# A hybrid Mamba-2 and Conformer layer: the prefix's 20 projection strips are taken ahead of all main columns

**Profiler page.** The page is one execution under the profiler, slowest core; times in us unless marked ns, Lnnn a source line. Parts: engine busy times, 40 slices in busy tenths (PEclk is TensorE's granted clock), DMA queues, the critical chain, the costliest instruction groups (busy, mean ns, idle before and its releaser), DMA issues.

```text
span 2670.8 us, 40983 instructions; the slowest of 8 cores (2656.3 to 2670.8 us)
## 1 busy us (share of the span) xinstructions
PE 2409.0 (90%) x15764; PEld 1491.3 (56%) x15764; DVE 1259.5 (47%) x1581; ACT 813.9 (30%) x1512; POOL 658.4 (25%) x760
## 2 busy tenths in 40 slices
PE   2599999899999999988779995999999999999991
PEld 0256666565556655554446663666656666665660
DVE  2645566645555465447753336444431144444114
ACT  2455444322222222225520002444420044443110
POOL 0000000455554555537311211111100111110330
PEclk9699999999999999988989997999999999999995
DMA  7813222334344344312335552444434444443437
GB/s 158 214 26 51 37 40 34 71 90 77 81 98 72 84 78 89 83 28 48 52 70 112 107 103 51 74 74 74 74 51 76 74 81 74 74 74 55 68 63 134
DMA packets 98335, 205.33 MB, mean 77 GB/s; under 512 B 25504, under 2 KB 46112, under 8 KB 98080
## 3 DMA queue, kind: packets, MB, share of 16 engines
q0 software_dynamic: 39312, 125.54, 28.8%
q1 hardware_dynamic: 58832, 77.18, 11.7%
HBM read 298.56 MB, written 33.04 MB: 124 GB/s over the span
## 4 chain that ended last, share of the span: by engine, by line
PE 84%; DVE 8%; issue 3%; DMA 2%; ACT 2%; SPq 0%; POOL 0%; DVEq 0%; ACTq 0%; POOLq 0%
PE pb L423 55%; PE pb L616 9%; PE pb L702 6%; PE pb L708 6%; DMA prm_s<-prm 1%; DVE arena L983 1%; DMA arena<-xT 1%; DVE arena L1196 1%; PE pb L556 1%; DVE arena L1259 1%; DVE arena L1228 1%; PE pb L553 1%; PE pb L589 1%; PE pb L593 1%; DVE arena L1175 1%
## 5 line engine op out<-in xcount | busy, mean ns | idle before, releaser
L423 PE MATMUL pb<-arena,wsl 128*128 128x363 bf16 (+5 forms) x10080 | 1615.2, 322 | 72.6 <-ACT work L886 33.9
L423 PEld LDWEIGHTS pb<-arena,wsl 128*128 128x128 bf16 x10080 | 988.8, 99 | 671.6 <-issue 115.9
L1027 DVE SCALAR_TENSOR_TENSOR work<-work,prm_s 128x1120 f32<-128x1120 bf16 (+2 forms) x304 | 416.5, 1370 | 497.0 <-ACT work L945 336.9
L616 PE MATMUL pb<-arena,work 128*128 128x342 bf16 (+1 forms) x1984 | 249.4, 284 | 5.5 <-DVE work L1125 5.5
L616 PEld LDWEIGHTS pb<-arena,work 128*128 128x128 bf16 x1984 | 163.2, 98 | 85.8 <-issue 11.9
L934 ACT CAST work<-pb 128x364 bf16<-128x364 f32 (+1 forms) x172 | 79.4, 463 | 349.1 <-PE pb L423 310.2
L708 PE MATMUL pb<-arena,wsl 128*128 128x363 bf16 (+1 forms) x1008 | 174.2, 322 | 10.4 <-DVE arena L1244 10.4
L702 PE MATMUL pb<-arena,wsl 128*128 128x363 bf16 (+1 forms) x1056 | 179.4, 319 | 0.0
L1251 DVE TENSOR_TENSOR arena<-arena,pb 128x363 f32<-128x363 f32 (+1 forms) x96 | 51.2, 533 | 269.4 <-PE pb L708 269.4
L1277 POOL DMA_DIRECT2D wsl<-w_up x86 | 45.5, 529 | 516.5 <-PE pb L423 496.8
L708 PEld LDWEIGHTS pb<-arena,wsl 128*128 128x128 bf16 x1008 | 99.5, 99 | 69.2 <-issue 12.5
(11 more groups left out here) (202 smaller groups left out, 2293.4 us busy)
## 6 DMA issues: line engine op xcount, KB each, us to landing
wsl<-w_up POOLq DMA_DIRECT2D x86, 512.0 KB, 6.3
wsl<-w_in POOLq DMA_DIRECT2D x72, 512.0 KB, 7.5
wsl<-w_down POOLq DMA_DIRECT2D x48, 352.0 KB, 5.1
work<-st_ssm SPq DMA_DIRECT2D x64, 256.0 KB, 3.6
o_sssm<-work SPq DMA_DIRECT2D x64, 256.0 KB, 2.6
wsl<-w_out POOLq DMA_DIRECT2D x32, 512.0 KB, 6.6
arena<-xT SPq DMA_DIRECT2D x16, 545.0 KB, 3.9
arena<-xT SPq DMA_DIRECT2D x8, 726.0 KB, 10.2
```

What stands on the lines that cost most here:

```text
L423: x = pe.matmul(pb[bank][:, 0:n], lhsT=w[:, k, :], rhs=rhs(k), start=(first and k == 0), stop=(last and k == nk - 1))
L616: x = pe.matmul(out, lhsT=diag[:, i, :], rhs=rhs, start=(i == 0), stop=(i == 30))
L1027: x = dve.scalar_tensor_tensor(out=dst[:, 0:n], in0=src[:, i:i + n], scalar=w[:, i:i + 1], in1=dst[:, 0:n], op0=ALU.mult, op1=ALU.add)
```

**Starting point.**

| what | value |
|---|---|
| median of 3 runs | 2666.97 us (2666.11 to 2961.32) |
| profiled execution | 2672.14 us, its slowest core's span 2670.8 us |
| TensorE busy | 2409.0 us, 90% of the span |
| VectorE busy, ScalarE busy | 1259.5 us (47%), 813.9 us (30%) |
| chain that ended last | TensorE 84%, VectorE 8%, issue 3%, DMA 2%, ScalarE 2% |
| DMA, mean of the span | 77 GB/s |
| weight strip of w_in, issue to landing | 512 KB, 7.5 us |

**Reference program.**

```python
h = rmsnorm(x, norm_mix_w)
proj = h @ w_in                                   # z | x,B,C | dt | cf_a | cf_g
xbc = silu(causal_dwconv(xbc, ssd_buf0, w4, b4))  # 4 taps, 3072 channels
dt = softplus(dt + dt_bias)
y, ssm = ssd_scan(x, dt, -exp(a_log), B, C, h0)   # recurrent over the sequence
```

**Modification.** The x tiles are cut smaller: six of 170 to 171 columns for the prefix and five of 224 for the main columns, in three buffers. The first four prefix strips (B) are multiplied tile by tile as the prefix is normalised. Then the other 16 prefix strips run, and after five of them one main tile is squared, summed and normalised among them. The main columns' dt and their 24 strips follow. The 20 weight strips of the prefix are thus read a second time for the main columns. There are four weight slots, not five, and the first weight load waits for the second x tile. The square root and VectorE's reciprocal give way to ScalarE's exp(-0.5 ln(v)). The dt tables are made in two parts, and the copy `o_cf_old` is issued later.

```diff
-NSLOT = 5
+NSLOT = 4
 NH0 = 3
 ORDER = list(range(16, 24)) + list(range(16))
+NXS, XSW = 3, 224
...
-NORM_TILES = [("p", a, n) for a, n in PREFIX_TILES] + [("m", a, n) for a, n in main_tiles(0)]
+NORM_TILES = [("p", a + i * ((n + 1) // 2), (n + 1 - i) // 2) for a, n in PREFIX_TILES for i in range(2)] + [("m", a, 224) for a in range(0, TM, 224)]
+NPN = 6
+NNT = len(NORM_TILES)
+NPS = 20
+MAIN_AT = (0, 3, 6, 9, 12)
...
+ORDER_P = ORDER[:4] + ORDER[8:]
+UNITS = [("pre", 16 + _s, 0, 16) for _s in ORDER_P]
...
+    order = []
+    for t in range(3):
+        order += [("xp", s, t) for s in ORDER_P[:4]] + [("dt", t)]
+    order += [("xp", s, t) for s in range(NK) for t in range(3)]
+    order += [("dt", j) for j in range(3, 6)]
+    order += [("xm", s, t) for s in ORDER for t in range(3)]
...
+        def prefix_tile(s, t):
+            c0, n = PREFIX_TILES[t]
+            unit = ("pre", 16 + s, 0, 16)
+            w = weights(unit)
+            take(BANK[("xp", s, t)], act_wrote, ("xp", s, t))
+            wait_h("p", c0 + n)
+            gemm(("xp", s, t), n, w, lambda k: hTp[:, k, c0:c0 + n], NK, *([("w", UNIT[unit])] if t == 2 else []))
+
+        def main_strip(s):
+            unit = ("in", 16 + s, 0, 16)
+            w = weights(unit)
             for t, (c0, n) in enumerate(XT):
                 take(BANK[("xm", s, t)], act_wrote, ("xm", s, t))
-                gemm(("xm", s, t), n, w, lambda k: hTm[:, k, c0:c0 + n], NK, *([wkey] if t == 2 else []))
-                if n_ == 0 and t == 1:
-                    dt_turn()
-            if n_ == 1:
-                dt_sums()
-            if s < 20:
-                if back is not None and back < 16:
-                    prefix_state(back)
-                back = s
-            elif s == 20:
-                prefix_turn(back)
-                back = None
+                wait_h("m", c0 + n)
+                gemm(("xm", s, t), n, w, lambda k: hTm[:, k, c0:c0 + n], NK, *([("w", UNIT[unit])] if t == 2 else []))
+
...
+        stat(0)
+        stat(1)
+        for t in range(3):
+            for i in range(4):
+                prefix_tile(16 + i, t)
+                if t < 2 and i in (0, 1 + t):
+                    stat(2 + 2 * t + min(i, 1))
+            dt_tile(t)
+        for s in range(NK):
+            prefix_tile(s, 0)
+            if s in (1, 2):
+                prefix_turn(15 + 2 * s)
+            prefix_tile(s, 1)
+            prefix_tile(s, 2)
+            if s > 2:
+                prefix_state(s - 3)
+            prefix_turn(16 + 2 * s if s < 2 else s - 2)
+            if s == 0:
+                dt_turn_p()
+            if s == 1:
+                dt_sums_p()
+            if s - 1 in MAIN_AT:
+                stat(NPN + MAIN_AT.index(s - 1))
+        for j in range(3, 6):
+            dt_tile(j)
+        prefix_state(13)
+        prefix_turn(14)
+        main_strip(16)
+        prefix_state(14)
         prefix_turn(15)
+        dt_turn_m()
+        main_strip(17)
         prefix_state(15)
+        dt_sums_m()
+        for s in ORDER[2:]:
+            main_strip(s)
...
+            act.activation(out=r, in_=pb[4 + j % 2][:, 0:n], func=AF.Ln, scale=1.0 / D, bias=epsb[:, 0:1]).then_inc(*act_wrote.post(("ln0", j)))
+            E.wait_ge(act_wrote, ("ln0", j))
+            act.activation(out=r, in_=r, func=AF.Exp, scale=-0.5).then_inc(*act_wrote.post(("r0", j)))
...
+        square(0)
+        root0(0)
+        E.wait_ge(prm_in, 0)
+        act.activation(out=A_bc, in_=A_bc, func=AF.Exp).then_inc(*act_wrote.post("A"))
+        square(1)
+        root0(1)
+        for t in range(2):
+            for i in range(4):
+                prefix_copy(16 + i, t)
+                if i in (0, 1 + t):
+                    square(2 + 2 * t + min(i, 1))
+                    root0(2 + 2 * t + min(i, 1))
+            dt_out(t)
+        for s in range(16, 20):
+            prefix_copy(s, 2)
+            if s < 18:
+                prefix_tap(s)
+        dt_out(2)
+        softplus("softplus_p", 2, 0, NP)
+        for s in (16, 17):
+            prefix_silu(s)
+            prefix_tap(s + 2)
+        for s in range(NK):
+            prefix_copy(s, 0)
+            if s in (1, 2):
+                prefix_out(15 + 2 * s)
+            if s == 0:
+                prefix_silu(18)
+            prefix_copy(s, 1)
+            if s > 0:
+                prefix_silu(s - 1)
+            prefix_copy(s, 2)
+            prefix_tap(s)
+            if s == 0:
+                prefix_silu(19)
+            if s < 2:
+                prefix_out(16 + 2 * s)
+            if s == 1:
+                wpre_exp()
+            if s - 1 in MAIN_AT:
+                root0(NPN + MAIN_AT.index(s - 1))
+            if s in MAIN_AT:
+                square(NPN + MAIN_AT.index(s))
+        prefix_silu(15)
+        for j in range(3, 6):
+            dt_out(j)
+        softplus("softplus_m", 5, NP, NP + NW)
+        for n_, s in enumerate(ORDER):
+            main_copies(n_, s)
+            main_tap(n_, s)
+            if n_ > 0:
+                silu_main(n_ - 1)
...
+        normalise(0)
+        normalise(1)
+        E.wait_ge(cm_in, 0)
+        dve.tensor_copy(out=cmb[:, 0:512], in_=cm[:, 0:512]).then_inc(*dve_wrote.post("consts"))
         E.wait_ge(act_wrote, "A")
         dve.tensor_scalar(out=A_bc, in0=A_bc, scalar1=-1.0, scalar2=None, op0=ALU.mult).then_inc(*dve_wrote.post("A"))
-
-        for j, (kind, a, n) in enumerate(NORM_TILES):
-            r = rst0[j % 2][:, 0:n]
-            dst = hTp if kind == "p" else hTm
-            E.wait_ge(act_wrote, ("sd0", j))
-            dve.reciprocal(out=r, in_=r).then_inc(*dve_wrote.post(("r0", j)))
-            E.wait_ge(dve_wrote, ("r0", j))
-            for k in range(NK):
-                x = dve.scalar_tensor_tensor(out=dst[:, k, a:a + n], in0=xst[j % 2][:, k, 0:n], scalar=pn[:, k, 0:1], in1=r, op0=ALU.mult, op1=ALU.mult)
-            x.then_inc(*dve_wrote.post(("h", j)))
-
-        def dt_tables():
+        for j in range(2, NPN):
+            normalise(j)
...
+        for s in range(16, 20):
+            prefix_taps(s)
+        for s in range(NK):
+            if s > 2:
+                prefix_h(s - 3)
+            if s > 1:
+                prefix_x(s - 2)
+            prefix_taps(s)
+            if s == 0:
+                dt_tables_p()
+            if s == 1:
+                dt_tables_p2()
+            if s - 1 in MAIN_AT:
+                normalise(NPN + MAIN_AT.index(s - 1))
+        prefix_h(13)
+        prefix_x(14)
+        main_taps(0)
+        prefix_h(14)
         prefix_x(15)
+        dt_tables_m()
+        main_taps(1)
         prefix_h(15)
+        dt_tables_m2()
+        for n_ in range(2, 24):
+            main_taps(n_)
...
         pool.dma_start(out=wdt.rearrange("p k c -> p (k c)"), in_=w_dt).then_inc(*wdt_in.post(0))
-        loads(2)
+        for q in range(4):
+            E.wait_ge(x_in[1][q], 1)
+        loads(NSLOT)
+        E.wait_ge(x_in[2][3], 5)
         pool.dma_start(out=hist_x.rearrange("p s f -> p (s f)"), in_=st_x).then_inc(*histx_in.post(0))
-        loads(NSLOT)
+        loads(NPS + NSLOT)
...
         x_tile(0)
         sp.dma_start(out=prm[:, :], in_=prm_d).then_inc(*prm_in.post(0))
-        for j in range(1, 6):
+        x_tile(1)
+        x_tile(2)
+        sp.dma_start(out=cm[:, :], in_=c_m).then_inc(*cm_in.post(0))
+        for j in range(3, NNT):
             x_tile(j)
```

More of the change, by code:

```diff
@@ L92, with normed @@
 PREFIX_TILES = [(a, b - a) for a, b in zip(PB, PB[1:])]
-NORM_TILES = [("p", a, n) for a, n in PREFIX_TILES] + [("m", a, n) for a, n in main_tiles(0)]
+NORM_TILES = [("p", a + i * ((n + 1) // 2), (n + 1 - i) // 2) for a, n in PREFIX_TILES for i in range(2)] + [("m", a, 224) for a in range(0, TM, 224)]
[3 more added lines that the diff above has]
+MAIN_AT = (0, 3, 6, 9, 12)
+def normed(kind, end):
+    return max(j for j, (k, a, n) in enumerate(NORM_TILES) if k == kind and a < end)
 XT, WT, YT = main_tiles(X0), main_tiles(W0), main_tiles(HALO)
-UNITS = []
+ORDER_P = ORDER[:4] + ORDER[8:]
+UNITS = [("pre", 16 + _s, 0, 16) for _s in ORDER_P]
 for _s in ORDER:
@@ L205, in build_program @@
     gv = arena[:, b0:b0 + KH * NY].rearrange("p (k t) -> p k t", k=KH)
-    xst = [arena[:, d0 + i * 2 * NK * 394:d0 + (i + 1) * 2 * NK * 394].bitcast(F32).rearrange("p (k t) -> p k t", k=NK) for i in range(2)]
+    xst = [arena[:, d0 + i * 2 * NK * XSW:d0 + (i + 1) * 2 * NK * XSW].bitcast(F32).rearrange("p (k t) -> p k t", k=NK) for i in range(NXS)]
+    dtf = arena[:, d0 + NXS * 2 * NK * XSW:d0 + NXS * 2 * NK * XSW + 2 * (NP + NW)].bitcast(F32)
+    assert d0 + NXS * 2 * NK * XSW + 2 * (NP + NW) <= b0
     def xc(s):
@@ L236, in build_program @@
     A_bc = prm[:, 1092:1124]
-    sq0 = RE.take(NK * 394, BF16).rearrange("p (k t) -> p k t", k=NK)
-    rst0 = [RF.take(394) for _ in range(2)]
+    RF.take(11264 // 4)
+    rst0 = [RF.take(XSW)]
+    RE.take(8192 // 4)
+    sq0 = RE.take(NK * XSW, BF16).rearrange("p (k t) -> p k t", k=NK)
```

(71 more changed lines are left out.)

174 lines of the change are left out of this document (61 added, 113 removed).

**Forecast.** TensorE was taken as the limit once its operands are there, starving before. Early prefix strips 76 us, minus 15 for main sums and dt, plus 8 for the last prefix state, minus 6 for stalls: 63 us, so 2604 us, range 2580 to 2630.

**Outcome.** Faster: a run takes 1.6% less time than it did.

The kernel after takes 2628.24 us (median of 4 runs, 2625.91 to 2714.84) against 2667.14 us before: 39 us less between the medians, and a ratio of 0.9842 with a 95% interval of 0.9822 to 0.9862, so 1.6% faster. Ratios here compare undisturbed runs alone: in some runs of every kernel the cores of one die show a lower granted clock and the time is some per cent longer, as in the 2714.84 us here.

A forecast was written before the change was run, and what follows sets the result against it.

The forecast's parts named there:

- What bounds the head: Head of the projection: TensorE starves until its first projection matmul at 136.84 us; prefix strips can fill that time.
- First four strips done at 80 us, 8 us more for the next weights: Projection head: first four prefix strips end at 80 us instead of 164, plus 8 for next weights: 76 us won.
- The main columns' sums of squares and dt rows, 15 us that would now stand inside the dense stretch: Projection: about 15 us of TensorE work no longer lies ahead of 137 us but in the dense stretch: minus 15.
- Short stalls of 6 us in the prefix strips: Prefix strips: ScalarE is busy for near 7 of TensorE's 8 us per strip, so short stalls: minus 6 us.
- The last prefix state under main strips, 8 us won: End of the projection: the 6.54 us wait at 491 us goes, with 1 to 3 us beside it: plus 8.
- The way to a slower kernel, weights at twice the rate that choke the DMA: Prefix strips: weights and main x choke the DMA, 16 strips wait 5 us each, 80 us lost: 2684 us; slower 0.04.

The follow-up runs named there:

- the early copy: The kernel after, with the copy o_cf_old issued right behind the last x tile, not behind the 13th o_x store: 2634.36 us, ratio 0.9854.

**Why the forecast was right in direction and too large.**

The prediction was 2604 us, with a range of 2580 to 2630 us and 0.62 for faster by over 2%. Measured were 2628.24 us, just inside the range, and 1.6% faster, so the likelier of the two outcomes did not come. Forecast were 63 us of gain, measured 39.

**What bounds the head: right.** It said that TensorE starves while x is loaded and normalised, and that prefix strips can fill that time. The first projection matmul moved from 136.84 to 29.83 us, and in the first 100 us TensorE was busy for 66.5 us instead of 33.9. This, TensorE working through the head instead of waiting, is the main cause of the 39 us. Part of it is the quicker head by itself: with the new loading and normalising under the old order of strips the kernel took 2654.72 us (ratio 0.9939), some 16 of the 39 us; the rest came with the new order. By the start of the scan stage it is 23.3 us for the head and 26.4 for the order, or 39.6 for the order once the copy described below is out of its way. The prediction did not make that split, and the split isn't final: in the run with the new head alone the last x tile took 32.07 us to land instead of 9.56, beside five weight strips and that same copy, so the head alone may be worth more than was measured. No run tried that.

**First four strips done at 80 us, 8 us more for the next weights: close, with the wrong reason.** They were done at 85.1 us, 5 later than forecast. Of the 8 us for the next weights there came 6.4 on the slowest core, and mostly not for weights: those were 2.5 to 2.8 us late on three cores and in time on the others. The rest, 6.45 us on the slowest core, was a wait for ScalarE: it had the softplus, a table load of 1.28 us and four taps and SiLUs of 1.0 to 1.2 us to do before it could give the PSUM bank of a turned strip back.

**The main columns' sums of squares and dt rows, 15 us that would now stand inside the dense stretch: right.** Five sums of 1.54 us and 7.5 us of dt are 15.2 us.

**Short stalls of 6 us in the prefix strips, since ScalarE would be near its limit: wrong, none came beyond the wait just told.** From 120 to 230 us TensorE was busy for 110.0 of 110 us and ScalarE for 73.9, which is 5.3 us for each 7.9 us strip and not 7. The tap costs what the prediction said, 1245 ns; the term was mis-sized by the evictions, SiLUs, squares and table loads put around it.

**The last prefix state under main strips, 8 us won: won in one stage and paid back in the next.** The wait of 6.54 us ahead of the last prefix state went, and with it 1.43 us beside it. But TensorE now comes to the scan stage before the others are ready: it waits there for ScalarE (3.86 us) and for GpSimd's first matrices (2.51 us), 6.4 us where the kernel before had 0.5, and behind these waits it is granted 0.66 of its clock for 10 us. That the old wait had hidden the new ones is read from their order; no run isolates it.

**The failed step is one that the prediction left out: the copy `o_cf_old`.** This is a 3328 KB copy of an old state from DRAM to DRAM. The diff showed it moved from behind the x loads to the middle of the main strips (behind the 13th store of a strip's last columns), and the sum had no term for it. In the kernel after it takes 20.4 to 30.0 us by core, and what is issued beside it is late: stores take up to 26.4 us instead of 5 to 6, weight strips 19.5 us (median) instead of 7.4 over the whole kernel. A main strip takes 7.45 us, and ScalarE wants a store's buffer back 10.0 us after the store is issued. TensorE stood for 10.6 us on the slowest core and then ran at half its clock for some of what followed. With the copy taken out of the projection stage alone, the scan stage began 13.2 us earlier (433.0 against 446.2 us), 12.2 of it won behind the point where the copy had been issued. That is 62.9 us ahead of the kernel before (495.9). That it is nearly the 63 of the forecast is luck in part: the first strips were later than forecast, the stalls on ScalarE did not come, and some 3.5 us of the 495.9 were that same copy beside the last x tiles (in the old order, moving it late brought the scan's start to 492.4 us). Putting the copy back behind the x loads (ratio 0.9854), or issuing it from ScalarE's queue (TensorE waited 7.0 to 13.1 us), did not help; the same late place in the old order cost nothing (ratio 0.9990), where a store has 25.0 us.

**The second term left out: the scan stage itself became longer,** from 667.9 to 674.4 us with the same matmuls. Its entry costs some 9 us more (5.9 us of waits and an estimated 3.4 for the lower clock behind them), and some stretches at half the clock fewer later on give a part back. With the copy moved out of the projection the stage lasted 680.9 us, and only 3.5 of the 13.2 us reached the end (2624.70 us), too little for the intervals to tell from nothing. There TensorE was granted half its clock behind five to seven of its eight short waits of 1.31 us, in the kernel after behind two to four of them; each such stretch costs about 1.5 us (4.16 less 2.64 us for the same 16 matmuls), and within each kernel the cores with more of them have the longer stage (678.1 us with five, 681 with seven). That this is why the saving was lost is read from the traces. A shift of the stage by 1.7 us of added matmuls removed one stretch of seven and not the rest, so what sets them is not settled.

**The way to a slower kernel, weights at twice the rate that choke the DMA: did not come.** In the kernel after the slowest core waits for no weight strip of the projection but the first (9.87 us ahead of its first projection matmul, as the change holds the first weight load back until the second x tile has landed), and three others for 2.5 to 2.8 us more; from 120 to 230 us the DMA share is 0.50. With the copy out of the projection, weights were still 1.1 to 3.9 us late once on six cores, at the first strip after the four early ones. More came where the copy joined in: with the copy in the prefix strips a weight strip was 4.47 us late on the slowest core.

**What to carry to other kernels.**

When a stage starves TensorE during loading, pull in any work that needs only the part already loaded, even if its weights must be read again; but first try how much the loading gives by itself, here at least 16 of 39 us. When strips become shorter, recount the slack of all that is paced by strips, from the place where the buffer is really waited for: a store had 25.0 us and now has 10.0. Put a large DRAM-to-DRAM copy into a stage with slack in both its stores and its weights; moving it to another queue does not shield the others. And take a saving ahead of a stage as won only when the next stage's entry and its granted clock have been read too.

**What the runs showed of the hardware that I had not expected.**

- Transfers from three queues, issued beside each other, took nearly the same time to land: a copy of 3328 KB 26.5 us, weight strips of 512 KB 26.1 and stores of 25.5 KB 25.9 (medians of three each).
- An idle time of 1.31 us on TensorE can be followed by 3.4 us at the lower of its two levels (1.2 instead of 2.4 GHz), or not, in one trace and at the same point of the loop. The cores of a run are much alike in it: seven stretches on each with the early copy, two to four in the kernel after.
- A kernel without any wait on the copy was only 3.5 us faster, within the noise, than one that lost 12.2 us to it, since the next stage took 680.9 us instead of 674.4.
